# Aligned buffer spaces, two activation sums moved to GpSimd, and one convolution moved from the C pair to the B product, in a fused encoder layer

### What is the reference?

```python
def mixer_inputs(x, norm_w, w_in, q_norm_w, k_norm_w):
    xn = rms_norm(x, norm_w)
    h, gb, gc, q, k, v, g_conv, g_attn = jnp.split(xn @ w_in, SPLITS, axis=-1)
    ...
    u = gc * h
    return u, gb, q, k, v, g_conv, g_attn

def causal_conv(u, prefix, w):
    up = jnp.concatenate([prefix, u], axis=1)
    y = w[0] * up[:, 0:t] + w[1] * up[:, 1:t + 1] + w[2] * up[:, 2:t + 2]
    ...

def block_output(x, y_conv, y_attn, g_conv, g_attn, w_out, norm_ffn_w, w_gate, w_up, w_down):
    merged = jax.nn.sigmoid(g_conv) * y_conv + jax.nn.sigmoid(g_attn) * y_attn
    x = x + merged @ w_out
    xn = rms_norm(x, norm_ffn_w)
    return x + (jax.nn.silu(xn @ w_gate) * (xn @ w_up)) @ w_down
```

### What was edited?

Three things are changed.

- One buffer space (`act1_space`) was 18576 bytes per partition and is rounded up to 18688, a multiple of 128; every space behind it (the weight buffers and rings, the late sums) starts 112 bytes later.
- The sums T1 and T2 are made by GpSimd in pieces of 128 x 576 instead of by VectorE: twelve pieces of T1 after the staging of steps 1 to 6 of the second head group, two per step, and eight pieces of T2 in the last step. T1 gets a place of its own in the late space, T2 the one that T1 had, T3 that of the former shared T2/T3 buffer. VectorE and ScalarE handle T2 before T1; the first late products wait for the two low parts one at a time.
- In a late group the convolution of channel tile 0 moves from the end of the C pair into the B product: behind the product of the quarter (1,1), before the first quarter is read out of its bank.

```diff
@@ -184,9 +184,10 @@
 TH = TOK // 2
 LN = TH // 2
 LATE_FEAT = OUT_SLAB - FEAT
-
-
-T1_STEPS, T2_STEPS, T3_STEPS, T4_STEPS = 6, 8, 11, 12
+ACT1_BYTES = -(-(2 * TOK * 4 + 2 * UW * 4) // P) * P
+
+
+T1_PARTS, T2_PARTS, T3_STEPS, T4_STEPS = 12, 20, 3, 4
 
 
 def late_slot(v, prod):
@@ -230,11 +231,11 @@
             [("xn_f", [P, 2, D], F32), ("wbc_f", [P, D], F32), ("raw_f0", [P, 2048], F32), ("raw_f1", [P, 2048], F32),
              ("ring_o", [P, 2, 2, 512], F32R)])
 
-        ([X], [t1_hi, t1_lo, t4_hi, t4_lo], [_, t1_f, _, t4_f], [V, kT, q_hi, k_hi, vst, ck, cv, ks, vsmp, qs, mask, window]) = overlay(
+        ([X], [t1_hi, t1_lo, t4_hi, t4_lo], [_, t2_f, _, t4_f], [V, kT, q_hi, k_hi, vst, ck, cv, ks, vsmp, qs, mask, window]) = overlay(
             "x_space", NT * D * 4,
             [("X", [P, NT, D], F32)],
             [("t1_hi", [P, 4, TH], F32R), ("t1_lo", [P, 4, TH], F32R), ("t4_hi", [P, 4, TH], F32R), ("t4_lo", [P, 4, TH], F32R)],
-            [("t1_pad", [P, 4, TH], F32), ("t1_full", [P, 4, TH], F32), ("t4_pad", [P, 4, TH], F32), ("t4_full", [P, 4, TH], F32)],
+            [("t1_pad", [P, 4, TH], F32), ("t2_full", [P, 4, TH], F32), ("t4_pad", [P, 4, TH], F32), ("t4_full", [P, 4, TH], F32)],
             [("V", [P, NT + 1, NKV * HD], F32), ("kT", [P, 2, P + TOK], F32),
              ("q_hi", [P, 2, 4, P], F32R), ("k_hi", [P, 2, 2 * P], F32R), ("v_stage", [P, 2, 2, P], F32),
              ("cache_k_rows", [P, 2, P], F32), ("cache_v_rows", [P, 2, P], F32),
@@ -250,14 +251,14 @@
             [("act0", [P, 2, 2, TOK], F32R)],
             [("w_sums", [P, 2, 3, 512], F32), ("ring_s", [P, 1, 2, 512], F32R), ("prod1", [P, 320], F32)],
             [("t2_hi", [P, 4, TH], F32R), ("t2_lo", [P, 4, TH], F32R)])
-        ([A, U, S, k_full, halves], [act1], [ring_a, u3_f], [_, UL], [_, t23_f]) = overlay(
-            "act1_space", 2 * TOK * 4 + 2 * UW * 4,
+        ([A, U, S, k_full, halves], [act1], [ring_a, u3_f], [_, UL], [_, t3_f]) = overlay(
+            "act1_space", ACT1_BYTES,
             [("branch", [P, 2, TOK], F32), ("u", [P, UW], F32), ("gate", [P, 2, G], F32), ("k_full", [P, 2 * P], F32),
              ("halves", [P, P], BF16)],
             [("act1", [P, 2, 2, TOK], F32R)],
             [("ring_a", [P, 4, 2, 512], F32R), ("u3", [P, 320], F32)],
             [("branch_pad", [P, 2, TOK], F32), ("late_u", [P, 2, UW], F32)],
-            [("branch_pad2", [P, 2, TOK], F32), ("t23_full", [P, 4, TH], F32)])
+            [("branch_pad2", [P, 2, TOK], F32), ("t3_full", [P, 4, TH], F32)])
         acts = [act0, act1]
         third = [b[:, T3, :, :].rearrange("p k c -> p (k c)")[:, 0:SLAB] for b in xc]
         ([raw0, raw1, w_hi0, w_lo0, w_hi1, w_lo1], [ring_w, h_act0, h_act1], [_, _, gate0, _, gate1],
@@ -270,10 +271,10 @@
              ("h_hi1_pad", [P, 2, 640], F32), ("gate1", [P, 2, 640], F32)],
             [("raw0_pad", [P, SLAB], F32), ("junk", [P, SLAB], F32)],
             [("late_raw", [P, 2 * SLAB], F32), ("late_ring", [P, LRING, 2, 512], F32R)])
-        ([sum_l, p1_l, u3_l, tmp_l], [_, S_g]) = overlay(
+        ([sum_l, p1_l, u3_l, tmp_l], [t1_f, S_g]) = overlay(
             "late_space", 3 * 512 * 4 + 3 * TH * 4,
             [("late_sums", [P, 3, 512], F32), ("late_p1", [P, TH], F32), ("late_u3", [P, TH], F32), ("late_tmp", [P, TH], F32)],
-            [("late_sums_pad", [P, 3, 512], F32), ("late_gate", [P, 2, G], F32)])
+            [("t1_full", [P, 4, TH], F32), ("late_gate", [P, 2, G], F32)])
         raw = [raw0, raw1]
         ws = [[w_hi0, w_lo0], [w_hi1, w_lo1]]
         raw_f = [raw_f0, raw_f1]
...
@@ -773,11 +774,41 @@
                         if (i, j, g) == (1, 3, 1):
                             stage_low_v(0, 0)
 
+            def t1_part(n):
+
+                op, k = divmod(n, 4)
+                if op:
+                    gp.wait_ge(t_part, n - 3)
+                t = t1_f[:, k, :]
+                a = t if op else x_quad(0, 0, 1)[:, k, :].bitcast(F32)
+                b = (x_quad(0, 0, 0), x_quad(1, 0, 1), x_quad(1, 0, 0))[op][:, k, :].bitcast(F32)
+                gp.tensor_tensor(t, a, b, ALU.add if op == 1 else ALU.subtract).then_inc(t_part, 1)
+
+            def t2_part(n):
+
+                op, k = divmod(n, 4)
+                if n == 0:
+                    gp.wait_ge(small_out, 32)
+                    gp.wait_ge(v_staged, 2 * STEPS)
+                gp.wait_ge(t_part, T1_PARTS + n - 3)
+                t = t2_f[:, k, :]
+                if op == 0:
+                    ins = gp.tensor_tensor(t, x_quad(0, 1, 1)[:, k, :].bitcast(F32), t1_f[:, k, :], ALU.subtract)
+                else:
+                    ins = gp.tensor_tensor(t, t, x_quad(1, 1, 1)[:, k, :].bitcast(F32), ALU.add)
+                ins.then_inc(t_part, 1)
+
             for i in range(2):
                 for t in range(STEPS):
                     split_lo_quarters(Slab(PAIR_SLAB + t + 1, 10, i))
                     if t + 1 < STEPS:
                         stage(i, t + 1)
+                    if i == 1 and 1 <= t < 7:
+                        t1_part(2 * t - 2)
+                        t1_part(2 * t - 1)
+                    if i == 1 and t == STEPS - 1:
+                        for n in range(8):
+                            t2_part(n)
                 split_lo_quarters(Slab(PAIR_SLAB + 9, 10, i))
                 if i == 0:
                     stage(1, 0)
@@ -1052,15 +1083,13 @@
                     act.wait_ge(l_sum, 4 * v + {S1_PROD: 1, S2_PROD: 2, S3_PROD: 3, S4_PROD: 4}[prod])
                 act.activation(late_view(n, 0), late_source(prod), ACT.Copy).then_inc(l_hi, 1)
 
-            act.wait_ge(t_step, T1_STEPS)
+            act.wait_ge(t_part, T2_PARTS)
+            act.wait_ge(s3_done, 2 * SLOTS)
+            act.activation(t2_hi[:, :, :], t2_f[:, :, :], ACT.Copy).then_inc(t_hi, 1)
+            unit(1, 8, 0)
             act.wait_ge(small_out, 32)
-            act.wait_ge(v_staged, 2 * STEPS)
             act.activation(t1_hi[:, :, :], t1_f[:, :, :], ACT.Copy).then_inc(t_hi, 1)
-            unit(1, 8, 0)
             unit(1, 8, 1)
-            act.wait_ge(t_step, T2_STEPS)
-            act.wait_ge(s3_done, 2 * SLOTS)
-            act.activation(t2_hi[:, :, :], t23_f[:, :, :], ACT.Copy).then_inc(t_hi, 1)
             unit(1, 8, 2)
             late_slot_hi(0)
             unit(1, 9, 0)
@@ -1071,7 +1100,7 @@
             late_slot_hi(3)
             act.wait_ge(t_step, T3_STEPS)
             act.wait_ge(gemm_ready, 3 * LATE_FEAT)
-            act.activation(x_quad(0, 0, 1), t23_f[:, :, :], ACT.Copy).then_inc(t_hi, 1)
+            act.activation(x_quad(0, 0, 1), t3_f[:, :, :], ACT.Copy).then_inc(t_hi, 1)
 
             def late_pair(v):
                 i, kind = LATE[v]
@@ -1477,20 +1506,6 @@
                     dve.wait_ge(sg_used, e + 1)
                     dve.tensor_tensor(o, o, a, ALU.add).then_inc(merged, 1)
 
-            def t1_part(n):
-
-                op, h = divmod(n, 2)
-                rows = slice(2 * h, 2 * h + 2)
-                t = t1_f[:, rows, :]
-                if n == 0:
-                    dve.wait_ge(v_staged, 2 * STEPS)
-                    dve.wait_ge(small_out, 32)
-                if op:
-                    dve.wait_ge(t_step, n - 1)
-                a = t if op else x_quad(0, 0, 1)[:, rows, :].bitcast(F32)
-                b = (x_quad(0, 0, 0), x_quad(1, 0, 1), x_quad(1, 0, 0))[op][:, rows, :].bitcast(F32)
-                dve.tensor_tensor(t, a, b, ALU.add if op == 1 else ALU.subtract).then_inc(t_step, 1)
-
             def t_op(out, a, b, op, wait=None):
 
                 if wait is not None:
@@ -1538,33 +1553,32 @@
                         if 3 * t + u and bt % 4 == 1:
                             conv(i, bt // 4, bu)
                         unit(i, t, u)
-                        if (i, t) == (1, STEPS - 1):
-                            t1_part(2 * u)
-                            t1_part(2 * u + 1)
                 out_transposed(i, STEPS - 1, 2)
                 if i == 0:
                     for jj in range(2):
                         for g in range(NG):
                             unit(i, 8 + jj, g)
 
-            t_op(t23_f[:, :, :], x_quad(0, 1, 1).bitcast(F32), t1_f[:, :, :], ALU.subtract, T1_STEPS)
+            dve.wait_ge(t_part, T2_PARTS)
+            dve.wait_ge(s3_done, 2 * SLOTS)
+            t_op(t4_f[:, :, :], x_quad(0, 1, 0).bitcast(F32), t2_f[:, :, :], ALU.subtract)
+            t_op(t3_f[:, :, :], t2_f[:, :, :], x_quad(0, 0, 0).bitcast(F32), ALU.subtract)
+            t_low(1, t2_lo[:, :, :], t2_f[:, :, :], t2_hi[:, :, :])
             unit(1, 8, 0)
-            t_op(t23_f[:, :, :], t23_f[:, :, :], x_quad(1, 1, 1).bitcast(F32), ALU.add, T1_STEPS + 1)
+            dve.wait_ge(t_step, 2)
+            dve.wait_ge(t_lo, 1)
+            t_low(2, t1_lo[:, :, :], t1_f[:, :, :], t1_hi[:, :, :])
             unit(1, 8, 1)
-            t_low(1, t1_lo[:, :, :], t1_f[:, :, :], t1_hi[:, :, :])
```

(28 more changed lines are left out.)

### What does the profiler show before the change?

One profiled execution on the slowest core, in us unless ns is written; L12 is line 12 of the kernel. 1 busy time (PEld: TensorE's weight loads), 2 busy tenths in 40 slices (PEclk: granted clock), 3 DMA queues, 4 the chain that ended last, 5 costly groups with the idle time before them and its releaser, 6 DMA issues.

```text
span 1687.9 us, 28319 instructions
## 1 busy us (share of the span) xinstructions
PE 1659.6 (98%) x10751; PEld 1545.5 (92%) x10751; DVE 1051.4 (62%) x1605; ACT 727.1 (43%) x1631; POOL 942.4 (56%) x854
## 2 busy tenths in 40 slices
PE   7999999999999899999999999999999999999999
PEld 7999899898898899999788999999989999999997
DVE  5466664635566964574667667667686555555555
ACT  6333566636665322223236544444454343333331
POOL 3544433333332444443349878878888566666662
PEclk9999999999999999999999999999999999999999
DMA  5211111111110111113231332333333222222222
GB/s 177 48 38 37 47 33 32 37 37 32 36 44 13 38 50 41 48 49 125 80 100 51 101 112 89 100 105 96 101 125 111 77 76 77 87 75 88 81 83 75
DMA packets 125858, 120.44 MB, mean 71 GB/s; under 512 B 24218, under 2 KB 107454, under 8 KB 125728
## 3 DMA queue, kind: packets, MB, share of 16 engines
q1 hardware_dynamic: 120160, 115.89, 22.0%
q10 hardware_dynamic: 4896, 2.36, 0.5%
q0 software_dynamic: 672, 0.43, 0.1%
HBM read 113.34 MB, written 5.32 MB: 70 GB/s over the span
## 4 chain that ended last, share of the span: by engine, by line
PE 92%; DVE 5%; issue 1%; ACT 1%; DMA 0%; POOL 0%; SPq 0%; DVEq 0%; ACTq 0%
PE banks L2291 28%; PE banks L1951 22%; PE banks L2352 15%; PE banks L2180 11%; PE banks L2229 6%; PE banks L2115 2%; PE banks L2097 2%; PE banks L1974 2%; PE banks L2077 1%; PE banks L1987 1%; PE banks L2374 1%; DVE branch L1591 1%; PE banks L1964 0%; PE banks L2086 0%; DVE t_full L1498 0%
## 5 line engine op out<-in xcount | busy, mean ns | idle before, releaser
L1951 PE MATMUL banks<-x_hi,w_hi 128*128 128x384 f32 x720 | 252.9, 351 | 0.0
L2291 PE MATMUL banks<-xc_hi,ring_a 128*128 128x256 f32 (+1 forms) x1200 | 247.6, 296 | 1.6 <-DVE u L1849 1.6
L1951 PE MATMUL banks<-x_lo,w_hi 128*128 128x384 f32 x720 | 243.8, 339 | 0.0
L1951 PE MATMUL banks<-x_hi,w_lo 128*128 128x384 f32 x720 | 243.4, 338 | 0.0
L805 POOL TENSOR_TENSOR ring_a<-raw_f,ring_a 128x512 fp32r<-128x512 f32 x133 | 190.1, 1442 | 22.4 <-ACT ring_a L1179 21.1
L2291 PEld LDWEIGHTS banks<-xc_hi,ring_a 128*128 128x128 f32 x1200 | 196.4, 190 | 2.2 <-DVE u L1849 1.8
L640 POOL TENSOR_TENSOR w_lo<-w_raw,w_hi 128x256 fp32r<-128x256 f32 x80 | 60.2, 783 | 214.0 <-ACT w_hi L858 214.0
L2291 PE MATMUL banks<-xc_lo,ring_a 128*128 128x256 f32 (+1 forms) x600 | 177.7, 296 | 0.0
L1887 DVE TENSOR_TENSOR X<-banks,X 128x512 f32<-128x512 f32 x190 | 123.8, 683 | 41.9 <-PE banks L2352 41.0
L1951 PEld LDWEIGHTS banks<-x_hi,w_hi 128*128 128x128 f32 x720 | 135.2, 188 | 4.4
L2180 PE MATMUL banks<-x_hi,late_ring 128*128 128x288 f32 x640 | 132.5, 298 | 5.1 <-DVE x_lo L1503 3.0
(11 more groups left out here) (322 smaller groups left out, 4203.4 us busy)
## 6 DMA issues: line engine op xcount, KB each, us to landing
raw_f<-in_w_gate SPq DMA_DIRECT2D x88, 256.0 KB, 3.1
raw_f<-in_w_up SPq DMA_DIRECT2D x88, 256.0 KB, 3.2
raw_f<-in_w_down SPq DMA_DIRECT2D x88, 256.0 KB, 2.8
w_raw<-in_w_in SPq DMA_DIRECT2D x64, 256.0 KB, 3.4
late_raw<-in_w_in SPq DMA_DIRECT2D x40, 256.0 KB, 3.1
X<-in_x_prompt SPq DMA_DIRECT2D x16, 512.0 KB, 7.1
w_raw<-in_w_out SPq DMA_DIRECT2D x16, 256.0 KB, 3.0
out_y_prompt<-X SPq DMA_DIRECT2D x16, 256.0 KB, 2.0
```

Source lines behind the costliest of these rows:

```text
L1951: mm = pe.matmul(banks[:, bank, 0:G], ws[slot][w][:, kt * P:(kt + 1) * P], xs[x][:, kt, g * G:(g + 1) * G], start=(kt == 0 and n == 0), st ...
L2291: mm = pe.matmul(banks[:, bank, 0:nb], ring(n)[:, w, k * P:(k + 1) * P], xc[x][:, X_OF_PROD[j], k, 0:nb], start=(start and k == 0 and z == 0),
```

### How long did it take before?

| | |
|---|---|
| median of three runs | 1690.0 us (1688.46 to 1690.57) |
| the profiled execution | 1689.58 us, span 1687.9 us |
| TensorE busy | 1659.6 us, 98% of the span |
| VectorE, ScalarE, GpSimd busy | 1051.4, 727.1 and 942.4 us (62%, 43%, 56%) |
| chain that ended last | TensorE 92%, VectorE 5% |

### Faster or slower?

The edit saved 1.2% of the run time.

| kernel | median us | lowest to highest |
|---|---|---|
| before, measured beside the changed kernel | 1689.5 | 1688.46 to 1690.57 |
| changed | 1669.05 | 1668.9 to 1669.41 |

The ratio is 0.9879, with a 95% interval of 0.9862 to 0.9896: 20.5 us, or 1.2%, less. The profiled execution has a span of 1667.0 us against 1687.9 us.

What follows compares the result with a forecast made beforehand. TensorE was taken to bound the kernel, leaving only its idle time and clock to win. 9 us gained at the handover less 1 us for the convolution gave about 8 us less: 1682 us, between 1677 and 1688 us.

Steps and rivals of the forecast that it cites:

- the handover: Between 520 and 590 us, attention to late products: 7.8 us of TensorE idle time and most clock loss go, 9 us.
- from the new alignment I expect nothing: Buffer spaces starting at new addresses after the padding: no gain expected, no size given.
- lost clock: Behind TensorE's gaps between 520 and 590 us: granted clock 0.91 for 20 us, estimated 1.8 us, most of it won back.
- The remaining wait: TensorE between 520 and 590 us: about 1 us of idle time stays while ScalarE empties the last bank.
- Twenty pieces at 1.6 us: T1 and T2 sums on GpSimd in the attention: 32 us in all, two a step fitting in its idle time.
- The moved convolution: B product of late groups: stands before the first bank's release and next weight sums, losing 0.5 us per group, 1 us in all.
- The rival named in the prediction: GpSimd's sums slow VectorE's attention softmax, convolution delays each next pair by 3 us: about 1694 us; slower had chance 0.07.

### Why was the prediction right about the handover and wrong about the time?

**The step that failed: "from the new alignment I expect nothing".** The forecast was 1682 us, 8 us under 1690; the kernel took 1669.05, which is 20.5 us less than the kernel before in the same measurement (1689.5). The forecast put the alignment at nothing and gave no reason; it is half of the gain. With one buffer space padded from 18576 to 18688 bytes and nothing else changed, the kernel took 1679.86 us beside 1690.23; with everything but the padding it took 1679.95. TensorE bounds this kernel at 98% of the span, and the padding moved the weight buffers that it reads to a multiple of 128 bytes: 24 matmuls of 384 columns went from 4.24 to 4.16 us, 318 of the output projection (512 columns) from 74.58 to 72.41 us, 48 of the down product from 11.19 to 10.91 us. That the operand's own start is the cause, and not the traffic or the place of other buffers, is shown by shifting it: with the hidden activations, which the down product reads, and the buffers behind them 16 bytes off, the down product's runs went back to 11.19 us, the other groups did not, and the kernel took 1673.69 us. With only the buffers behind the weight space off, it took 1668.92, as good as unchanged.

**Why it was missed.** The prediction took the matmuls' length as given and looked for gain only in idle time and in the clock. The kernel before showed otherwise: on one line, with one shape, matmuls whose moving operand came from the weight space took 397 ns and those from an aligned space 389 ns. A line's matmuls have to be read by operand, and put beside the buffers' addresses, for this to be seen. The Trainium skill, "SBUF — State Buffer", § Operand start alignment, requires only that an operand starts at a multiple of its element size, and says of itself that it is "about legality, not speed". The runs here agree that 16 bytes off is legal, and add the speed.

**The handover: right in mechanism, a little small in size.** The handover is the stretch from the attention to the late products (the features of the second half of the channels). Taking T1 and T2 from VectorE was to save 7.8 us of TensorE's idle time between 520 and 590 us and most of 1.8 us of lost clock, 9 us. Without the padding, the idle time there fell from 8.76 to 0.58 us, that is by 8.2; the granted clock of the last 20 us, 0.91 before, was 1.00. A mean of 0.91 means that a part of that stretch ran at 1.2 GHz and not at 2.4, right behind the stretches in which TensorE idled. The two make 8.2 + 1.8 = 10.0 us, and the kernel gained 10.3. The remaining wait was put at 1 us and is 0.6. The 1.8 us of the clock are an estimate from the granted clock. These runs do not separate the moved sums from what came with them, the new order on VectorE and ScalarE and the waits one at a time.

**GpSimd: right.** Twenty pieces at 1.6 us were forecast; a piece took 1.41 us. They fit: the last T2 piece starts at 529.4 us, 8 us before VectorE uses T2, and the attention shows no new wait for it.

**The moved convolution: forecast a loss of 1 us, measured nothing.** With the convolution put back, and the rest of the change kept, the kernel took 1669.1 us beside 1669.05. The forecast put 1.86 + 5.24 us of convolution in front of the release of the first bank, but these lines were the other tile's, which stayed. The one that moved took 0.95 and 4.04 us in the kernel before and 0.94 and 3.13 us within the B product, and TensorE did not wait for it. What TensorE does wait for, 0.4 us in each group, lies behind the other tile's convolution, as the prediction said.

**The rival named in the prediction** (GpSimd's sums slow the softmax, and the convolution delays the next pair, 1694 us) did not come about in either part.

**What is not settled.** Why the start of an operand changes a matmul's time is not shown. The features' gain of 3.3 ns on 2160 matmuls would be 7 us; with the padding alone the first late product began only about 2.7 us earlier (567.3 against 570.0 us). TensorE's idle time between 56 and 545 us was 5.9 us there against 5.1 before, so waits that the profile shows explain less than 1 us of the difference; the rest stays open. The feed-forward part of the changed kernel also lost some: its waits for VectorE's gate sum to 3.0 us in two places instead of 1.5 in one.

### What carries over to other kernels?

Where TensorE bounds a kernel, let every buffer that it reads start on a multiple of 128 bytes in the partition (starts 16 and 64 bytes past one were measured here, with float32r operands); one odd-sized space in front shifts all behind it, and the cost is spread over thousands of matmuls, so no wait shows it. To find it in a profile, split a line's matmuls by operand and compare equal shapes: a constant difference of 5 to 8 ns was an address here, not a queue. And when a change has several parts, give the one that looks like housekeeping its own run before calling it nothing.

### What was not expected of the hardware?

- A matmul of 512 columns takes about 7 ns more when its moving operand starts 16 bytes past a multiple of 128 (output projection, 74.58 against 72.39 us for 318); 64 bytes past one it is hardly better (74.33 us).
- With a stationary operand 16 bytes past, a matmul of 512 columns takes 4 to 6 ns more (11.19 against 10.91 us for 48, 13.99 against 13.74 us for 60) and one of 384 columns 3.3 ns; 64 bytes past, the 384-column one is as fast as on a multiple of 128, and 48 of the 512-column ones take 10.99 us.
- The late products, with 288 columns and their stationary operand in the same space, hardly felt it: 99.06 us before and 98.87 us after for a run of 744. Why they are spared was not tried.
